# Split weights and activations at other addresses of on-chip memory: six relative places instead of one

**Trace summary.** The page is one execution under the profiler, slowest core; times in us unless marked ns, Lnnn a source line. Parts: engine busy times, 40 slices in busy tenths (PEclk is TensorE's granted clock), DMA queues, the critical chain, the costliest instruction groups (busy, mean ns, idle before and its releaser), DMA issues.

```text
span 1091.9 us, 20359 instructions
## 1 busy us (share of the span) xinstructions
PE 1064.0 (97%) x8807; PEld 1032.8 (95%) x8807; DVE 697.2 (64%) x698; ACT 516.1 (47%) x558; POOL 92.6 (8%) x90
## 2 busy tenths in 40 slices
PE   6999999999999999999999999999999989999997
PEld 5999999999999999999989888999979989999997
DVE  4765655766858666655689656686636657655552
ACT  5534444635755554444485555423333555444344
POOL 2000000100202200000025700000000021000001
PEclk8999999999999999999999999999999989999998
DMA  8466566465454466666536532333323453665541
GB/s 281 145 232 218 176 201 211 133 214 190 120 193 154 157 205 218 186 198 192 162 106 225 154 116 77 123 110 116 116 78 122 149 193 116 231 193 191 192 154 39
DMA packets 147193, 179.89 MB, mean 165 GB/s; under 512 B 3966, under 2 KB 134259, under 8 KB 147139
## 3 DMA queue, kind: packets, MB, share of 16 engines
q1 hardware_dynamic: 146464, 177.55, 50.2%
q0 software_dynamic: 400, 1.43, 0.4%
q10 hardware_dynamic: 274, 0.13, 0.0%
HBM read 178.05 MB, written 1.05 MB: 164 GB/s over the span
## 4 chain that ended last, share of the span: by engine, by line
PE 88%; DVE 5%; ACT 4%; issue 3%; POOL 1%; DVEq 0%; ACTq 0%; POOLq 0%
PE ps L1376 26%; PE ps L1377 26%; PE ps L1378 26%; PE ps L1722 2%; ACT w_hi L1040 2%; DVE w_lo L1196 1%; PE ps L1680 1%; PE ps L1679 1%; ACT ar L340 1%; DVE w_lo L1188 1%; PE ps L1761 0%; PE ps L1702 0%; POOL ss L934 0%; PE ps L1759 0%; DVE ar L686 0%
## 5 line engine op out<-in xcount | busy, mean ns | idle before, releaser
L1196 DVE TENSOR_TENSOR w_lo<-stage,w_hi 128x2048 fp32r<-128x2048 f32 (+1 forms) x165 | 380.7, 2313 | 207.3 <-ACT w_hi L1040 207.3
L1376 PE MATMUL ps<-x_hi,w_lo 128*128 128x256 f32 (+1 forms) x1480 | 418.5, 283 | 5.3 <-DVE ar L705 1.9
L1377 PE MATMUL ps<-x_lo,w_hi 128*128 128x256 f32 (+1 forms) x1480 | 414.7, 280 | 0.0
L1378 PE MATMUL ps<-x_hi,w_hi 128*128 128x256 f32 (+1 forms) x1480 | 414.5, 280 | 0.0
L1040 ACT ACTIVATE w_hi<-stage 128x2048 fp32r<-128x2048 f32 (+1 forms) x165 | 313.3, 1905 | 206.9 <-PE ps L1378 202.1
L1376 PE MATMUL ps<-a_hi,w_lo 128*128 128x256 f32 (+1 forms) x1112 | 310.8, 279 | 3.1 <-DVE a_lo L1202 2.3
L1378 PE MATMUL ps<-a_hi,w_hi 128*128 128x256 f32 (+1 forms) x1112 | 309.4, 278 | 0.0
L1377 PE MATMUL ps<-a_lo,w_hi 128*128 128x256 f32 (+1 forms) x1112 | 309.4, 278 | 0.0
L1376 PEld LDWEIGHTS ps<-x_hi,w_lo 128*128 128x128 f32 x1480 | 281.2, 190 | 11.1 <-issue 7.7
L1377 PEld LDWEIGHTS ps<-x_lo,w_hi 128*128 128x128 f32 x1480 | 280.8, 190 | 0.0
L1378 PEld LDWEIGHTS ps<-x_hi,w_hi 128*128 128x128 f32 x1480 | 280.7, 190 | 0.0
(11 more groups left out here) (293 smaller groups left out, 844.0 us busy)
## 6 DMA issues: line engine op xcount, KB each, us to landing
stage<-in_w_in_dram SPq DMA_DIRECT2D x36, 1024.0 KB, 5.3
stage<-in_ffn_w_up_dram SPq DMA_DIRECT2D x22, 1024.0 KB, 5.4
stage<-in_ffn_w_down_dram SPq DMA_DIRECT2D x22, 1024.0 KB, 5.1
stage<-in_w_ffn_in_dram SPq DMA_DIRECT2D x22, 1024.0 KB, 5.1
stage<-in_ffn_w_gate_dram SPq DMA_DIRECT2D x21, 1024.0 KB, 5.4
stage<-in_w_ffn_out_dram SPq DMA_DIRECT2D x11, 1024.0 KB, 5.1
stage<-in_w_gate_dram SPq DMA_DIRECT2D x8, 1024.0 KB, 5.7
stage<-in_w_out_dram SPq DMA_DIRECT2D x8, 1024.0 KB, 5.4
```

What stands on the lines that cost most here:

```text
L1196: nc.vector.tensor_tensor(o, i, b.bitcast(F32), ALU.subtract).then_inc(s["lo_ready"], 1)
L1376: nc.tensor.matmul(o, wl, xh, start=start, stop=False, skip_group_check=skip)
L1377: nc.tensor.matmul(o, wh, xl, start=False, stop=False, skip_group_check=skip)
L1378: return nc.tensor.matmul(o, wh, xh, start=False, stop=stop, skip_group_check=skip)
```

**Starting point.**

| | before |
|---|---|
| median of three runs | 1099.2 us (1092.39 to 1103.02) |
| profiled execution: its own time, and its span | 1093.6 us, 1091.9 us |
| TensorE matmul busy | 1064.0 us (97%), 8807 instructions |
| TensorE weight load busy | 1032.8 us (95%), 8807 instructions |
| VectorE busy | 697.2 us (64%) |
| ScalarE busy | 516.1 us (47%) |
| DMA | 179.89 MB, mean 165 GB/s |
| mean granted TensorE clock | 0.988 of full speed |
| engines in the chain that ended last | PE 88%, DVE 5%, ACT 4%, issue 3%, POOL 1% |

**Computes.**

```python
def swiglu(x, w_gate, w_up, w_down):
    return (jax.nn.silu(x @ w_gate) * (x @ w_up)) @ w_down

h = h + 0.5 * swiglu(rmsnorm(h, ffn1_norm[l]), ffn1_w_gate[l], ffn1_w_up[l], ffn1_w_down[l])
n = rmsnorm(h, mix_norm[l])
z = n @ w_in[l]
...
h = h + merged @ w_out[l]
```

**Change tried.**

`w_hi` and `w_lo` get slots of 2052 floats, of which 2048 are used, so that each slot begins 16 bytes further on within its tile. Unused tiles (`gap_w`, `gap_x`, `gap_a`) stand between the tiles; `small` and `warm` go to the end. `a_hi` and `a_lo` become the halves of one tile that begins with four unused floats. Tiles are placed in the order of their declarations.

```diff
         stage = sb("stage", [P, RING, SLAB], F32)
-        w_hi = sb("w_hi", [P, RING, SLAB], F32R)
-        w_lo = sb("w_lo", [P, RING, SLAB], F32R)
-
-        small = sb("small", [P, 96], F32)
+
+        w_hi = sb("w_hi", [P, RING, SLAB + 4], F32R)[:, :, 0:SLAB]
+        gap_w = sb("gap_w", [P, 48], F32)
+        w_lo = sb("w_lo", [P, RING, SLAB + 4], F32R)[:, :, 0:SLAB]
+        gap_x = sb("gap_x", [P, 16], F32)
         x_hi = sb("x_hi", [P, DC, X_ROW], F32R)[:, :, 0:L2]
         x_lo = sb("x_lo", [P, DC, X_ROW], F32R)[:, :, 0:L2]
-        warm = sb("warm", [P, 16], F32)
-        a_hi = sb("a_hi", [P, DC, SEQ], F32R)
-        a_lo = sb("a_lo", [P, DC, SEQ], F32R)
+        gap_a = sb("gap_a", [P, 24], F32)
+        a_both = sb("a_both", [P, 4 + 2 * DC * SEQ], F32R)[:, 4:].rearrange("p (two c t) -> p two c t", two=2, t=SEQ)
+        a_hi, a_lo = a_both[:, 0], a_both[:, 1]
...
         rcol = sb("rcol", [P, 2, 8], F32)
+        small = sb("small", [P, 96], F32)
+        warm = sb("warm", [P, 16], F32)
```

**After the run.** The kernel now needs 2.0% more time.

The change made the kernel slower: 1118.39 us (1116.08 to 1121.06, 10 runs) against 1095.98 us (1092.39 to 1103.02, 10 runs), a ratio of 1.0201 with a 95% interval of 1.0177 to 1.0225. The profiled execution spans 1117.4 us, 25.5 us more than before. The granted TensorE clock is 0.988 in both, and the counts of instructions and the megabytes moved are the same.

What follows compares the result with a forecast made beforehand. TensorE was taken to bound the kernel; +17.7 - 1.8, about +16 us, plus some 2 us for 272-column products, gave about 1117 us from 1099. Shaded towards no change, it predicted 1112 us, range 1085 to 1140.

Steps and rivals of the forecast that it cites:

- That TensorE sets the time, and that only the pitch can move it: Three product lines hold 26% each of the chain of waits; only addresses move, so any effect shows in their matmuls' pitch.
- The places: 256-column products, before: 192; after: x 160, 144, 128 (high weights), 176, 160, 144 (low); second buffer 208, 192, 176 and 224, 208, 192.
- The line: Matmul pitch: one cycle more for each 4 bytes the place falls, from 113.3 ns at 192 and 126.7 ns at 128.
- The two terms: 256-column products: x 4.4 ns more each, +17.7 us; second buffer 0.55 ns less each, -1.8 us; together about +16 us.
- The 272-column products: Products with 272 columns, at place 128 before the change, were to add some 2 us.
- The rival: In the 272-column products, width alone makes the 32 cycles, so nothing changes: 1099 us; chance of within 1% 0.37.
- The strongest way to be faster: 16-byte steps break a weight/moving read lockstep: 3.3 ns less over 7272 matmuls, 1075 us; chance of over 1% faster 0.18.

**Why the prediction was right in direction, and wrong in its steps.**

The main cause, shown: the pitch of the large products depends on where the moving row lies against the weight block. (Place, below: start of the moving row minus start of the weight block, modulo 256 bytes. Pitch: distance from one matmul's start to the next. Weight slabs lie in three slots; x and the second buffer hold the activations.) With weights and both activation buffers moved 16 bytes together, so that no distance changed, the kernel took 1090.27 us against 1094.54; with the second buffer alone moved against the weights it took 1104.45, with the slots moved by 16-byte steps alone 1113.04, and with 64-byte steps 1117.37. After the change, which took the kernel from 1095.98 to 1118.39 us, five of the six pairs of slot and buffer ran at 117 to 120 ns a product, where 113.3 was the rule before.

- **That TensorE sets the time, and that only the pitch can move it: right.** The code lines of the three matmuls that make up each large product hold 78% of the chain that ended last before and 82% after, and the longer pitch accounts for 24.3 of the 25.5 us between the two profiled spans.
- **The places: wrong.** The prediction laid the tiles end to end, and got 160, 144, 128 for x on the high weights, with the low weights 16 bytes apart. The built program rounds the starts of tiles up to 32 bytes; the places were 192, 176, 160 for x and 240, 224, 208 for the second buffer, alike for high and low weights.
- **The line, one cycle more for each 4 bytes that the place falls: wrong, and this is the step that failed.** A cycle is 0.417 ns at 2.4 GHz. The line was drawn from two rows of unlike width: 113.3 ns for 256 columns at place 192 and 126.7 ns for 272 columns at place 128. With 256 columns at place 128 the pitch measured 118.7 ns, where the line says 120.0. At place 64 it was 117.8 (line: 126.7), and at place 0 119.9, where the line promised its best, 106.7. Above 192 it rises as well: 119.2 at 208, 119.9 at 224, 117.1 at 240.
- **The two terms: both mis-sized, in opposite ways.** x was to cost 4.4 ns a product, +17.7 us, and cost 2.24 ns, +8.9 us; with slot 0 it had not moved against the weights at all. The second buffer was to gain 0.55 ns, -1.8 us, and lost 4.68 ns, +15.4 us. The sum of 16 us came near to 24 us because one error hid part of the other, and that is luck. With the places as built, the same line would have given about +6.6 us for x and -11.0 us for the second buffer, a kernel 4 us faster (an estimate that weighs the three slots alike). So the total of 1112 us, a rise of 13 us from the 1099 it started from, is no evidence for the line; the measured rise was 22.4 us, to 1118.39.
- **The 272-column products, +2 us by the line: wrong.** Their mean pitch on x went from 126.63 to 125.63 ns, some -0.5 us over 456 of them; with steps of 64 bytes, at three places, it was 126.3.
- **The rival, that width alone makes the 32 cycles above the columns and so nothing changes: wrong.** With 256 columns, place 128 took 118.7 ns, 29 cycles above the columns, against 16 at place 192. So at one width the same change of place makes 13 of the 16 cycles between the two rows, and the prediction was right to lean towards place; what failed is the straight line through the two. How much width adds is open, since no run had a stretch of 272 columns with every product at place 192.
- **The strongest way to be faster, that steps of 16 bytes break a lockstep between the weight and the moving reads: not seen.** With those steps alone the kernel was 1.59% slower.

**What to carry to other kernels.**

Where TensorE's pitch sets the time, the distance between its two operands' addresses moved the pitch by up to 6% and this kernel by 2%: read the pitch from starts in the timeline, for each slot and buffer apart, and keep every pair at one distance that has been measured as good. One pair at the good distance among pairs at others is not enough: with steps of 64 bytes the second buffer at place 192 in slot 1 ran at 117.7 ns in all its 20 slabs. Take addresses from the built program and not from the declarations, because a rounded start moves everything behind it. Two rows that differ in two things (here width and place) carry no slope; a sum that comes out right is tested term by term before its mechanism is believed.

**What the runs showed of the hardware that was not expected.**

- At 2.4 GHz (granted clock 1.00 in these stretches) the best pitch for 256 columns was 272 cycles (113.3 ns), and the worst steady one 288 (119.9 ns). The order of places by pitch has no slope: 192, at the better of its two levels, is best of the nine places measured, and both neighbours 16 bytes away (176: 118.7 ns, 208: 119.2 ns) are 5% worse. That the places repeat every 256 bytes was not tested by itself.
- A place does not fix the pitch alone. In before, all at place 192, some stretches run at a second level. The timeline of TensorE in before, 192 matmuls between the two rows:

```profile
845.43 0.28 PE L1376 MATMUL ps<-a_hi,w_lo 128*128 128x256 f32 x1
...
868.04 0.28 PE L1376 MATMUL ps<-x_hi,w_lo 128*128 128x256 f32 x1
```

  That is 22.61 us / 192 = 117.8 ns, held over four slabs, at the addresses that give 113.3 elsewhere. With distances mixed, whole slabs at place 192 hold the upper level, some of them in regular alternation with slabs at the lower. What sends a stretch to one level or the other is open. In the profiled execution of before the excess of the means over 113.3 ns is worth about 8 us (an estimate: 3288 x 1.0 ns and 3984 x 1.2 ns); whether it makes the spread of before, 1091.53 to 1103.99 us, is not shown.
- Why the distance matters is open as well: no run shows what meets what. The Trainium skill, "TensorE: Matmul & The Clock Gate", section "Step-by-step: what each phase is for", says that the moving operand and the weight load have independent read ports, so that loading the next weights takes no read bandwidth from the running matmul. By that alone the distance between the two should not matter. Here it does, and the measurement decides: with both moved together 113.3 ns, with one moved against the other 117 to 120 ns. Whether it is their reads that meet is not shown.
